# Tokens by the weights' queue, half-channel starts, key scores three pieces later, and an earlier split at a norm's row

**Trace summary.** One profiled execution on the slowest core, in us unless ns is written; L12 is line 12 of the kernel. 1 busy time (PEld: TensorE's weight loads), 2 busy tenths in 40 slices (PEclk: granted clock), 3 DMA queues, 4 the chain that ended last, 5 costly groups with the idle time before them and its releaser, 6 DMA issues.

```text
span 3298.9 us, 54782 instructions
## 1 busy us (share of the span) xinstructions
PE 3108.4 (94%) x20874; PEld 2830.6 (86%) x20874; DVE 2249.7 (68%) x4198; ACT 1711.6 (52%) x2978; POOL 27.2 (1%) x52
## 2 busy tenths in 40 slices
PE   7899999999999799999999998989989999998998
PEld 6699999888888699999888888977888998997897
DVE  5769988866665769988766566567665666557555
ACT  4545577654544545577654444445333444445444
POOL 0000000000000000000000000000000000000000
PEclk9999999999999999999999999999999999999999
DMA  5255533455655155534455655644001554552464
GB/s 187 80 165 188 180 130 128 139 193 194 207 192 176 53 170 185 176 131 132 141 193 195 212 180 161 188 144 132 17 1 58 174 187 156 190 189 100 130 188 142
DMA packets 136932, 501.82 MB, mean 152 GB/s; under 512 B 15329, under 2 KB 15345, under 8 KB 136417
## 3 DMA queue, kind: packets, MB, share of 16 engines
q1 hardware_dynamic: 131040, 477.16, 44.9%
q0 software_dynamic: 5632, 21.17, 2.0%
HBM read 497.22 MB, written 1.05 MB: 151 GB/s over the span
## 4 chain that ended last, share of the span: by engine, by line
PE 84%; DVE 9%; ACT 3%; issue 2%; DMA 1%; POOL 0%; ACTq 0%; DVEq 0%; POOLq 0%; SPq 0%
PE bank L576 13%; PE bank L577 13%; PE bank L578 13%; PE bank L588 6%; PE bank L589 5%; PE bank L591 5%; PE bank L593 5%; PE bank L592 5%; PE bank L590 5%; PE bank L830 3%; PE bank L1118 1%; PE bank L1128 1%; ACT w_hi L1243 1%; PE bank L1150 1%; DVE hot_j L2161 1%
## 5 line engine op out<-in xcount | busy, mean ns | idle before, releaser
L1780 DVE TENSOR_TENSOR w_lo<-w_raw,w_hi 128x1024 fp32r<-128x1024 f32 x910 | 1112.0, 1224 | 640.5 <-ACT w_hi L1243 625.5
L1243 ACT ACTIVATE w_hi<-w_raw 128x1024 fp32r<-128x1024 f32 x910 | 955.5, 1052 | 401.4 <-PE bank L578 243.9
L576 PE MATMUL bank<-xt_hi,w_hi 128*128 128x256 f32 x3872 | 1104.7, 285 | 36.5 <-DVE w_lo L1780 17.6
L577 PE MATMUL bank<-xt_lo,w_hi 128*128 128x256 f32 x3872 | 1088.4, 281 | 0.0
L578 PE MATMUL bank<-xt_hi,w_lo 128*128 128x256 f32 x3872 | 1087.5, 281 | 0.0
L576 PEld LDWEIGHTS bank<-xt_hi,w_hi 128*128 128x128 f32 x3872 | 736.5, 190 | 46.2 <-DVE w_lo L1780 16.3
L577 PEld LDWEIGHTS bank<-xt_lo,w_hi 128*128 128x128 f32 x3872 | 736.7, 190 | 3.8
L578 PEld LDWEIGHTS bank<-xt_hi,w_lo 128*128 128x128 f32 x3872 | 735.7, 190 | 0.0
L588 PE MATMUL bank<-w_hi,act_hi 128*128 128x512 f32 x512 | 199.6, 390 | 3.0 <-DVE act_lo L2191 3.0
L589 PE MATMUL bank<-w_hi,act_hi 128*128 128x512 f32 x512 | 199.2, 389 | 0.0
L591 PE MATMUL bank<-w_lo,act_hi 128*128 128x512 f32 x512 | 199.2, 389 | 0.0
(11 more groups left out here) (503 smaller groups left out, 4328.6 us busy)
## 6 DMA issues: line engine op xcount, KB each, us to landing
w_raw<-in_peer_u SPq DMA_DIRECT2D x256, 512.0 KB, 3.4
w_raw<-in_peer_v SPq DMA_DIRECT2D x256, 512.0 KB, 3.4
w_raw<-in_ffn_in SPq DMA_DIRECT2D x176, 512.0 KB, 3.5
w_raw<-in_ffn_out SPq DMA_DIRECT2D x88, 512.0 KB, 4.3
w_raw<-in_w_qkv SPq DMA_DIRECT2D x24, 512.0 KB, 3.7
w_raw<-in_peer_q SPq DMA_DIRECT2D x16, 512.0 KB, 3.5
w_raw<-in_rw_rk SPq DMA_DIRECT2D x16, 512.0 KB, 3.3
w_raw<-in_kv_k SPq DMA_DIRECT2D x12, 512.0 KB, 3.5
```

The costliest lines, as they stand in the source:

```text
L576: e.matmul(out, wh, xh[:, k, :], start=k == 0, stop=False)
L577: e.matmul(out, wh, xl[:, k, :], start=False, stop=False)
L1243: e.activation(self.t.hi[m % SPLIT][:, :], self.t.raw[m % RAW][:, :], ACT.Copy).then_inc(s.weights_hi.tick(m), 1)
L1780: e.tensor_tensor(t.lo[m % SPLIT][:, :], t.raw[m % RAW][:, :], t.hi[m % SPLIT][:, :].bitcast(F32), ALU.subtract).then_inc(s.weights_lo.tic ...
```

**Starting point.**

| | before |
|---|---|
| median of 3 runs | 3305.98 us |
| the profiled execution's own time | 3300.9 us |
| its span | 3298.9 us |
| TensorE matmul (PE) busy | 3108.4 us, 94% |
| VectorE (DVE) busy | 2249.7 us, 68% |
| ScalarE (ACT) busy | 1711.6 us, 52% |
| mean granted TensorE clock | 0.982 |

**Computes.**

```python
def first_block(x, ...):
    for layer in range(DEPTH):
        mix = _diff_attention(x, ...) if layer < N_A_LAYERS else _stick_breaking(x, ...)
        x = _layer_norm(DEEPNORM_ALPHA * x + mix, ln_g[layer, 0], ln_b[layer, 0])
        ffn = _peer(x, peer_w_q[layer], peer_sub_keys[layer], peer_u[layer], peer_v[layer])
        x = _layer_norm(DEEPNORM_ALPHA * x + ffn, ln_g[layer, 1], ln_b[layer, 1])
    return x

def second_block(x, ...):
    h = x
    for layer in range(DEPTH):
        g = norm_g[layer]
        h = h + 0.5 * rms_norm(swiglu(rms_norm(h, g[0]), ffn_w_in[layer, 0], ffn_w_out[layer, 0]), g[1])
        u = rms_norm(h, g[2])
        m = rwkv7_time_mix(u, ...) if layer < N_A_LAYERS_2 else swa_sinks(u, k_sh, v_sh, ...)
        h = h + rms_norm(m, g[3])
        h = h + 0.5 * rms_norm(swiglu(rms_norm(h, g[4]), ffn_w_in[layer, 1], ffn_w_out[layer, 1]), g[5])
        ...
```

**Patch.**

- The constants `fixed` and the tokens' two blocks are loaded by SyncE's queue, ahead of the first weights, each with a semaphore of its own; GpSimd loads only `chan` and what follows. ScalarE and VectorE split the first three pieces ahead of the tokens' turns, and the work on lambda and the mask comes after the second piece.
- The first product of a stage waits for turn (1, 0), and for (1, 1) only at the fifth of eight channel groups (`late`). This is done in ten stages and in the output products of differential attention and RWKV.
- In the experts' stage the scores of head h are made after the queries of head h + 3, not h + 1 (`BEHIND = 3`).
- In `norm_row`, ScalarE splits the piece `first + 3` before it copies the norm's row, and for three feed-forward blocks it loads its function table there.

```diff
 class Tensor.run
-        e.wait_ge(*self.k.loaded("start"))
-        self.turn_split("x0", self.t.resid)
+        e.wait_ge(*self.k.loaded("fixed"))
+        self.turn_split("x0", self.t.resid, lambda tb: self.k.loaded(f"x{tb}"), 4)
...
-    def cols(self, n, bank, xh, xl):
+    def cols(self, n, bank, xh, xl, late=None):
...
         for k in range(KT):
+            if late and k == KT // 2:
+                e.wait_ge(*late)
...
 class Tensor.diff
-        e.wait_ge(*s.turned_lo(("x0", 1, 1)))
-        self.product_rows(begin["diff", "q"], (0, 1, 2, 3), xh, xl)
+        e.wait_ge(*s.turned_lo(("x0", 1, 0)))
+        self.product_rows(begin["diff", "q"], (0, 1, 2, 3), xh, xl, s.turned_lo(("x0", 1, 1)))
...
 class Tensor.peer
-        e.wait_ge(*s.turned_lo((tag, 1, 1)))
+        e.wait_ge(*s.turned_lo((tag, 1, 0)))
         for h in range(PH):
             if h >= 4:
                 e.wait_ge(*s.evac(("pr_q", layer, h - 4)))
-            self.cols(q + h, h % 4, xh, xl)
-            if h:
-                e.wait_ge(*s.evac(("pr_q", layer, h - 1)))
-                self.expert_scores(layer, h - 1)
-        e.wait_ge(*s.evac(("pr_q", layer, PH - 1)))
-        self.expert_scores(layer, PH - 1)
+            self.cols(q + h, h % 4, xh, xl, None if h else s.turned_lo((tag, 1, 1)))
+            if h >= BEHIND:
+                e.wait_ge(*s.evac(("pr_q", layer, h - BEHIND)))
+                self.expert_scores(layer, h - BEHIND)
+        for h in range(PH - BEHIND, PH):
+            e.wait_ge(*s.evac(("pr_q", layer, h)))
+            self.expert_scores(layer, h)
...
 class Tensor.ffn
-        e.wait_ge(*s.turned_lo((pre, 1, 1)))
+        e.wait_ge(*s.turned_lo((pre, 1, 0)))
...
-                    self.cols(n + w, (2 * i + w) % 4, self.t.xt_hi, self.t.xt_lo)
+                    self.cols(n + w, (2 * i + w) % 4, self.t.xt_hi, self.t.xt_lo,
+                              None if i or w else s.turned_lo((pre, 1, 1)))
...
 class Scalar.run
-        e.wait_ge(*self.k.loaded("start"))
-        self.turned_hi("x0", self.t.xt_hi)
+        self.pieces_to(SPLIT - 1)
+        self.turned_hi("x0", self.t.xt_hi, 4)
...
 class Scalar.norm_row
         for tb in range(TB):
             self.root((tag, tb), t.rs[:, tb, 2:3])
+        if tag in PLAIN.values():
+            e.preload_act_table_set("silu_and_others")
+        self.pieces_to(first + 3)
         e.wait_ge(*s.turned(("row", tag)))
         e.activation(t.rs_row[:, :], t.bank[7][:, 0:SEQ], ACT.Copy).then_inc(s.norm_s.tick(("row", tag)), 1)
...
 class Vector.run
-        e.wait_ge(*self.k.loaded("start"))
-        self.turned_lo("x0", self.t.xt_hi, self.t.xt_lo)
+        self.pieces_to(SPLIT - 1)
+        self.turned_lo("x0", self.t.xt_hi, self.t.xt_lo, 4)
...
 class Sync.run
+        e.dma_start(t.fixed[:, :], dram["fixed"]).then_inc(s.load["fixed"].tick(None), 16)
+        for tb in range(TB):
+            e.dma_start(t.resid[:, tb, :], dram["x"][tb * P:(tb + 1) * P, :]).then_inc(s.load[f"x{tb}"].tick(None), 16)
         for n, (src) in enumerate(self.k.pieces):
...
 class Pool.run
-        self.load("start", t.resid[:, :, :], dram["x"].rearrange("(b p) d -> p b d", p=P))
-        self.load("start", t.fixed[:, :], dram["fixed"])
-        self.load("start", t.chan[:, :], dram["chan"])
+        self.load("diff", t.chan[:, :], dram["chan"])
```

More of the change, by code:

```diff
@@ L489 @@
 PIECE_COST, TOP_COST, GATE_AT = 1550.0, 54800.0, 38600.0
+BEHIND = 3
 def top_piece(cost):
@@ L599, in rows, with product_rows @@
         last.then_inc(self.s.used.tick(n), 1)
-    def product_rows(self, n, banks, xh, xl):
+    def product_rows(self, n, banks, xh, xl, late=None):
         for k in range(KT):
+            if late and k == KT // 2:
+                self.e.wait_ge(*late)
             self.rows(n + k, banks, xh[:, k, :], xl[:, k, :], k == 0, k == KT - 1)
@@ L615, in last_rows, with product_out @@
                 last.then_inc(self.s.half.tick(tag), 1)
-    def product_out(self, tag, n, banks, xh, xl, first=True):
+    def product_out(self, tag, n, banks, xh, xl, first=True, late=None):
         for k in range(KT - HELD):
+            if late and k == KT // 2:
+                self.e.wait_ge(*late)
             self.rows(n + k, banks, xh[:, k, :], xl[:, k, :], first and k == 0, False)
@@ L759, in diff @@
         for tb in range(TB):
-            e.wait_ge(*s.turned_lo(("df_ot", tb, 1)))
+            e.wait_ge(*s.turned_lo(("df_ot", tb, 0)))
             for j in range(SPLIT):
@@ L765, in diff @@
         for j in range(SPLIT, KT - HELD):
+            if j == KT // 2:
+                e.wait_ge(*s.turned_lo(("df_ot", 1, 1)))
             self.rows(n + j, (0, 1, 2, 3), d.ot_hi[:, j, :], d.ot_lo[:, j, :], False, False)
@@ L844, in stick @@
         bank, xh, xl = t.bank, t.xt_hi, t.xt_lo
-        e.wait_ge(*s.turned_lo(("01", 1, 1)))
+        e.wait_ge(*s.turned_lo(("01", 1, 0)))
         for j in range(KT):
@@ L848, in stick @@
                 e.wait_ge(*s.evac(("sk_k", j - 4)))
-            self.cols(begin["stick", "k"] + j, j % 4, xh, xl)
+            self.cols(begin["stick", "k"] + j, j % 4, xh, xl, None if j else s.turned_lo(("01", 1, 1)))
         self.product_rows(begin["stick", "v"], (4, 5, 6, 7), xh, xl)
@@ L906, in swa_kv @@
         xh, xl = t.xt_hi, t.xt_lo
-        e.wait_ge(*s.turned_lo(("kv_g", 1, 1)))
+        e.wait_ge(*s.turned_lo(("kv_g", 1, 0)))
         for g in range(KV_HEADS):
-            self.cols(begin["kv", "k"] + g, g, xh, xl)
+            self.cols(begin["kv", "k"] + g, g, xh, xl, None if g else s.turned_lo(("kv_g", 1, 1)))
             if g == 2:
@@ L931, in swa @@
         bank = t.bank
-        e.wait_ge(*s.turned_lo(("pre12", 1, 1)))
+        e.wait_ge(*s.turned_lo(("pre12", 1, 0)))
         for j in range(KT):
@@ L935, in swa @@
                 e.wait_ge(*s.evac_v(("sw_q", j - 4)))
-            self.cols(begin["swa", "q"] + j, j % 4, t.xt_hi, t.xt_lo)
+            self.cols(begin["swa", "q"] + j, j % 4, t.xt_hi, t.xt_lo, None if j else s.turned_lo(("pre12", 1, 1)))
             if j == 2:
@@ L1067, in rwkv @@
         self.turn_split("rw_y", r.y, lambda tb: s.state_v(("y", 1)))
-        e.wait_ge(*s.turned_lo(("rw_y", 1, 1)))
-        self.product_out("post03", begin["rwkv", "o"], (4, 5, 6, 7), xh, xl)
+        e.wait_ge(*s.turned_lo(("rw_y", 1, 0)))
+        self.product_out("post03", begin["rwkv", "o"], (4, 5, 6, 7), xh, xl, late=s.turned_lo(("rw_y", 1, 1)))
     def chunks(self):
@@ L1355, in diff @@
         e, s, t, d, begin = self.e, self.s, self.t, self.t.diff, self.k.begin
[L1356 to L1359, removed]
         for j in range(KT):
             self.piece(begin["diff", "q"] + j)
+            if j == 1:
+                e.wait_ge(*s.heads_v(("df_lambda",)))
+                e.activation(d.neg_lam[:, 0:2], d.neg_lam[:, 0:2], ACT.Exp).then_inc(s.heads_s.tick(("df_lambda",)), 1)
+                e.activation(t.ident_r[:, :], t.ident, ACT.Copy)
+                e.activation(d.mask_r[:, :], d.mask[:, :], ACT.Copy).then_inc(s.heads_s.tick(("df_mask",)), 1)
         self.out_rows("df_q", (0, 1, 2, 3), d.q, begin["diff", "q"] + KT - 1)
@@ L1553, in swa_kv @@
             self.piece(n)
+        self.e.preload_act_table_set("silu_and_others")
         self.turned_hi("pre10", self.t.xt_hi)
@@ L1961, in diff @@
         e, s, t, d, begin = self.e, self.s, self.t, self.t.diff, self.k.begin
-        e.wait_ge(*self.k.loaded("diff"))
         lp = d.small[:, 0:256].rearrange("p (a b d) -> p a b d", a=2, b=2)
[L1964 to L1968, removed]
         for j in range(KT):
             self.piece(begin["diff", "q"] + j)
+            if j == 1:
+                e.wait_ge(*self.k.loaded("diff"))
+                self.step(e.tensor_tensor(d.lprod[:, :, :], lp[:, :, 0, :], lp[:, :, 1, :], ALU.mult))
+                e.tensor_reduce(d.neg_lam[:, 0:2], d.lprod[:, :, :], AX, ALU.add).then_inc(
+                    s.heads_v.tick(("df_lambda",)), 1)
+            elif j == 2:
+                e.wait_ge(*s.heads_s(("df_lambda",)))
+                self.step(e.scalar_tensor_tensor(d.neg_lam[:, 2:3], d.neg_lam[:, 1:2], LAMBDA_INIT, d.neg_lam[:, 0:1],
+                                                 ALU.subtract, ALU.subtract))
         work = self.rotate("df_q", d.q)
@@ L2553, in run @@
     def run(self):
-        e, s = self.e, self.s
+        e, s, t, dram = self.e, self.s, self.t, self.k.dram
+        e.dma_start(t.fixed[:, :], dram["fixed"]).then_inc(s.load["fixed"].tick(None), 16)
+        for tb in range(TB):
+            e.dma_start(t.resid[:, tb, :], dram["x"][tb * P:(tb + 1) * P, :]).then_inc(s.load[f"x{tb}"].tick(None), 16)
         for n, (src) in enumerate(self.k.pieces):
```

**Predicted.** TensorE was taken to bound the kernel almost everywhere, with matmuls busy for 94% of the span, so only waits could be won: 5 + 12 + 7 + 10 = 34 us, and 3306 - 34 = 3272 us, range 3256 to 3290.

**After the run.** Faster: a run takes 0.91% less time than it did.

| | before | after |
|---|---|---|
| median of 4 runs each | 3307.94 us | 3272.77 us |
| ratio to before, 95% interval | | 0.9909 [0.9894, 0.9924] |
| the profiled execution's own time | 3300.9 us | 3276.16 us |
| its span | 3298.9 us | 3274.1 us |
| TensorE matmul busy | 3108.4 us, 94% | 3109.3 us, 95% |

The kernel is about 0.9% faster. TensorE's busy time is the same in the two profiles, so the 24.8 us between their spans are idle time. A matmul at a low clock counts as busy for longer, so low-clock time that one stage saves and another loses does not show in this sum.

What follows compares the result with a forecast made beforehand.

Steps and rivals of the forecast that it cites:

- the start: Kernel start: splits lie in the tokens' load time, so the first product starts at about 15 us, not 20.14; 5 us won.
- the keys: Experts' keys, two layers: two more pieces of about 2.8 us hide nearly all of 11.3 us waiting; 6 us a layer, 12.
- half starts: Some 11 stage starts: each comes 0.9 us earlier, 10 us in all, of which 7 us are kept.
- the norms' rows: Five norm rows: the fourth piece, waited for 2.74 us at a row, is split before it; 2 us each, 10.
- The rival: Splits ahead of other ScalarE and VectorE work delay each stage's start 1 to 2 us; about 3320 us, chance 0.02 slower.

**Why the prediction was right, and where it was not.**

The forecast was 3272 us, as the sum of four gains: 5 us at the start, 12 us at the keys, 7 us from half starts, 10 us at the norms' rows. The kernel took 3272.77 us. The direction and the size of the whole are right; two of the four sizes, of the start and of the rows, are not. The closeness of the total is partly luck: the ratio of these runs gives 30 us (25 to 35), later runs beside the kernel before gave 25 us (20 to 30), and the four parts put alone into the kernel before add up to 21.5 us, not 34.

**The main cause is the keys.** TensorE used to wait 11.3 us in two layers for a transfer of the experts' keys. With only the scores of head h made behind the queries of head h + 3 instead of h + 1, the wait is 1.2 us and the kernel 12.5 us faster (ratio 0.9962 [0.9949, 0.9976]), which is 40 to 50% of the 25 to 30 us that the whole change brings. The forecast, two pieces of about 2.8 us standing in a wait of up to 5.8 us, and the slower matmuls after it gone too, was right in way and size. The second half of the reason counts: before, TensorE stood idle for 5.77 us ahead of the first layer's scores, its clock fell from 2.4 to 1.2 GHz, and from 175 to 182 us the mean granted clock was 0.62; with the later scores it is 1.00 there. In the traces the lead grows by 7.1 us in the first layer (0.3 to 7.4), for a wait that shrank by only 4.6 us (5.8 to 1.2), so 2.5 us come from the clock. In the second layer it grows by 8.5 us (7.4 to 15.9) for a wait of 5.5 us, so 3.0 us. The low clock lasted 6.8 us each time, of which TensorE worked for 5.2 and 6.1 us; half of that is 2.6 and 3.1 us. The page "TensorE: Matmul & The Clock Gate" of the Trainium skill (Terms) puts the penalty at the throttled time times (1 - K/N), with K/N the granted share of the clock, which at half clock is half of that time. The traces agree if only the part in which TensorE worked is counted; the whole 6.8 us would give 3.4 us.

**The start: 5 us were forecast, none were won.** The step that failed is that the splits of the first three pieces of weights would fit into the time in which the tokens load, with only the turns behind them. The forecast named the delay by 1.1 MB ahead of the weights, but did not work it through ScalarE's order. All three pieces are split ahead of the turned tokens, and the third lands at 14.86 us; the tokens lie turned from 9.92 us and wait 5.9 us for an engine that waits for a weight that the first product does not need. The first product starts at 19.03 instead of 20.14 us, and the kernel before with the new start alone took 3301.59 us, beside 3301.62 us without it. With one piece instead of three split ahead of the turns, the first product starts at 14.38 us and the kernel takes 3268.49 us where the whole change takes 3274.18 us beside it. So the 5 us were there; the order on ScalarE and VectorE kept them back.

**The half starts: 7 us were forecast, 4.3 us (1.3 to 7.3) measured alone.** A stage's first product now starts when the first half of the channels is split, and the way is right: at eight starts the wait for turns shrinks from 1.41 to 0.52 us, the 0.9 us that the last split takes. The forecast expected some of it to be given back at the next splits, and the interval just holds its 7 us. What it did not see is the loss at the keys: alone, the half starts lengthen that wait from 11.3 to 13.9 us. The transfer is issued behind VectorE's layer norm and does not move with TensorE's start, which makes 1.8 us of it; 0.8 us are a slower transfer in that execution. The whole change hides that wait, so this loss falls away there.

**The norms' rows: 10 us were forecast, 5.0 us (2.0 to 7.9) measured alone.** Two steps failed. At five rows TensorE waited 2.7 us for the fourth piece, and the forecast took all five waits as ended by the split that ScalarE now makes earlier. With that split moved alone, three of them fell from 2.7 us to 0.3 us or less. But the one ahead of the first feed-forward block only went from 2.73 to 1.96 us, since the row's own work stands ahead of the split on ScalarE there, and the one in the sliding-window attention only from 2.68 to 2.53 us, since VectorE makes the piece's low part behind work that waits for the row itself. And the forecast took the gain as kept: the row products that follow wait 3.5 us more for the next pieces' low parts (11.3 against 7.8 us).

**The rival did not come.** The forecast's way to a slower kernel was that splits moved ahead of other work would hold up turns, norms and the last scores by 1 to 2 us at each stage. The traces show that clearly at one place, the start, where the turns were held up by 5.9 us; since they came 5.2 us earlier as well, it only cost the gain.

**Open.** The ratios of the four parts alone multiply to 0.9935; the whole was measured at 0.9909 [0.9894, 0.9924] and, in later runs, at 0.9924 [0.9909, 0.994]. Whether the parts help each other beyond the 1.8 us at the keys isn't settled.

**What to carry to other kernels.**

A transfer that is issued late, and whose reader can be moved behind work that is ready, can be a cheap wait to remove, and its removal pays more than the wait where the idle stretch also drops the matmul clock. Work moved ahead in an engine's program order is only free if its inputs are there: compare the landing time of each input that the moved work waits for with the time at which the work behind it could start. Where a wait is for a piece that two engines make, both halves have to move: at the sliding-window attention ScalarE's half came earlier, VectorE's did not, and the wait stayed. Where one wait is shortened in a chain of equal steps (split, multiply, split), look at the next step's wait before counting the gain.

**What was not expected of the hardware.**

In the attention stage near 110 us, where TensorE is idle for nearly half of the time, the granted clock differs between executions whose instructions there are the same. The stretch from 110 to 120 us, in the kernel with the later scores alone, and then in the kernel with the earlier split at the rows alone (columns as in the sums by stretch above):

```profile
110.00:120.00 10.00, 5.92 (x46) 4.97 (x45) 8.61 (x18) 7.55 (x22) 0.00 (x0) 1.00 0.00 0
```

```profile
110.00:120.00 10.00, 7.94 (x34) 6.74 (x34) 7.53 (x15) 6.85 (x20) 0.00 (x0) 0.50 0.00 0
```

Neither change touches this stage, and yet one ran at 2.4 GHz and the other at 1.2 GHz, with 46 and 34 matmuls in the same 10 us. The profile of the whole change had the low clock there too, for 23.9 us, and lost 5.6 us against before in that stage (a lead of 0.3 us at 24 us, a lag of 5.3 us at 129 us). Without that loss its span and that of the kernel before would differ by some 30 us instead of 24.8 us (an estimate from these two leads). So a part of 4 or 5 us can't be read from a pair of single profiles.
